# Expert rows of both tables gathered as one 8 KB row, searches and choices in another order, and a changed front, in a hybrid decoder layer on 8 cores

## The chip, the cores and the metric

The kernel runs on the 8 cores of one Trainium2 chip as one program without traffic between the cores. Cores 0 to 3 are one die, cores 4 to 7 the other. The time of a run is in device microseconds of the slowest core. Below, PE is TensorE, DVE is VectorE, ACT is ScalarE, POOL is GpSimd and SP is SyncE, which here only starts plain DMAs.

## What is computed

One decoder layer over 512 tokens and 16 meta tokens, 1024 columns wide, in float32. Cut to what matters:

```python
hn = rms_norm(h, norm1_g)
p = hn @ w_in                        # [c_q 256 | c_kv 128 | k_rope 32 | B 512 | C 512 | u 512]
attn = mla_attention(c_q, c_kv, k_rope, ...)      # 8 heads, causal, low-rank q and kv
conv = B * causal_depthwise_conv3(C * u)
h = h + concat(rms_norm(attn), rms_norm(conv)) @ w_out
x2 = rms_norm(h, norm2_g)
q = x2 @ peer_w_query                # 8 heads x (128 | 128)
s1, s2 = q[..., 0, :] @ keys1.T, q[..., 1, :] @ keys2.T        # 128 scores each
v1, i1 = top_k(s1, 16); v2, i2 = top_k(s2, 16)
best, flat = top_k(v1[:, None] + v2[None, :], 16)
expert = i1[flat // 16] * 128 + i2[flat % 16]
act = gelu(sum(peer_u[expert] * x2)) # a row of 1024 from table u
h = h + sum(softmax(best) * act * peer_v[expert])              # a row of 1024 from table v
y = rms_norm(h, final_g)
```

Each token thus needs 8 heads x 16 = 128 rows of table u and as many of table v, of 4 KB each.

## The kernel before

Each core owns 64 tokens (TOK). It computes keys and values of all 528 positions itself, so that the cores exchange nothing. Every engine runs a program written out by hand, with semaphores between them; what stands first in an engine's program runs first.

**The front.** SP issues all loads in one queue (L295 to L331): gains, then for each of 8 blocks k of 128 columns the activations x and the first weights w_first, constants (identity, pair matrix, a row of counts, ones), rope tables, and the weights of the conv group `w_conv` in 12 pieces of 512 KB (three matrices B, C, u; `load_conv`, L305), with `w_uq` and `w_uk` between them. Then w_out. `wq0`, the query weights of the first pair of heads, is ordered once `q_done` has come; wq1 to wq3 (L331) wait for `gates_done` 2, since they lie where w_conv lay. PE multiplies x by w_first as the blocks arrive, and then fills the waits of the attention chain with the steps of two long products: `conv_cu(k)`, the C and u columns of the own 64 tokens, one in the lower and one in the upper 64 columns of the array, and `conv_b(k)`, where the B column for 64 tokens and the C and u columns for 32 positions of the halo each are computed (48 matmuls of w_conv in all, L342, since PE's matmuls go through one helper `mm`). `scores`, `turn_probs` and the latent product (`lat_done`, four calls of 128 columns, one for each pair of heads) follow, then w_uv, w_out, the residual `h1` and its transposition `hT`.

**The searches.** For each pair p of heads, `search(p)` on PE multiplies hT by wq[p] for side 0 and side 1 (`query`), ACT scales the result to `q_sb` (`take_query`), PE turns it (L587), ACT copies it to `qT`, and PE multiplies by the keys (`score_keys`). DVE's `choose(p)` takes the 8 largest of 128 scores of each side (MAX8 and FIND_INDEX8, `next8`), pairs them, takes the best 8 and looks their expert numbers up (`look_up`, L1020 to L1025, semaphore `chosen`), and then does the same for ranks 9 to 16. A partition of 128 holds a token and one of two heads, so a pair p has 16 rows for each partition and the four pairs make 64 rows.

**The gathers.** POOL (L810 to L819) issues one indirect DMA for each row of u and each row of v, 128 in all, each 128 partitions x 4 KB. They go to a ring of SLOTS = 28 slots of 4 KB a partition. The order is set by the table GATHERS at the top: the 8 rows of u of part 0, u of part 1, v of part 0, u of part 2, v of part 1 and so on (a part is half a pair, PART = 8 rows). A slot of a u row is free when its dot product is done (`u_dotted`), that of a v row when PE has added it (`v_added`).

**The sums.** `dot_rows(n)` on DVE (L1085) multiplies a u row by x2, which stays in PSUM bank pair Q[0], and adds up. After 8 rows ACT applies gelu (`gelu_of`, tile acts), DVE multiplies by the gate (`weigh`, L1095), and ACT writes for each row a diagonal matrix `w_diag` (6 buffers), by which PE multiplies the v row in two halves of 512 columns into one accumulating bank (`add_rows`). The orders on the engines are:

```python
# DVE                                # ACT                       # PE
choose(0); choose(1)                 gelu_of(0); gate_of(2)      search(0) ... search(1); search(2)
dot_rows(0); choose(2); weigh(0)     diag_of(0); take_query(3)   add_rows(part 0); search(3)
dot_rows(1); weigh(1); dot_rows(2)   gelu_of(1); diag_of(1)      add_rows(part 1) ... (part 7)
choose(3); weigh(2); ...             ...
```

At the end ACT sums squares of the result, PE adds the two halves of a token, and y is scaled and stored.

Of the kernel before, what the change touches and what calls it, by code (L numbers as in the profile page):

```python
# [45 lines left out]
WARM_UP = 2  # L46
# [13 lines left out]
SLOTS = 28  # L60
# [10 lines left out]
GATHERS = []  # L71
_parts = [(p, h) for p in range(PAIRS) for h in range(PARTS)]
for _n, _at in enumerate(_parts):
    GATHERS.append(("u", *_at))
    if _n:
        GATHERS.append(("v", *_parts[_n - 1]))
GATHERS.append(("v", *_parts[-1]))


def gather_rows():  # L80

    count = {"u": 0, "v": 0}
    rows = []
    for kind, p, h in GATHERS:
        for j in range(PART * h, PART * (h + 1)):
            rows.append((kind, p, j, count[kind]))
            count[kind] += 1
    return rows


ROWS = gather_rows()
AT = {(kind, n): g for g, (kind, _, _, n) in enumerate(ROWS)}


def build_program(nc):
# [6 lines left out]
    small_d, limit_d = dram("small", (128, NSMALL)), dram("limit", (128, 2, KTILES))  # L102
    x_d = dram("x_cols", (128, KD, L))
    own_d, gain_d = dram("own_split", (128, HALF_D)), dram("final_gain", (2, HALF_D + 128))
    wfirst_d = dram("w_first", (128, KD, FIRST))
    ropek_d, ropeq_d = dram("rope_k", (128, KTILES, 2, ROPE)), dram("rope_q", (TOK, 2, ROPE))
    wuq_d, wuk_d, wuv_d = dram("w_uq", (128, 2, HEADS * (NOPE + ROPE))), dram("w_uk", (128, 4, KVL)), dram("w_uv", (128, HEADS * VDIM))
    wconv_d = dram("w_conv", (3, 128, KD, DC))
    wout_d = dram("w_out", (2, 128, 4, D))
    wq_d, keys_d = dram("w_query", (PAIRS, 128, KD, DC)), dram("keys", (128, 2, NK))  # L110
    u_d, v_d = dram("experts_u", (NK * NK, D)), dram("experts_v", (NK * NK, D))
# [3 lines left out]
    with ctx:  # L115
# [32 lines left out]
        expert = sb(ctx, "expert", [128, PAIRS, TOPK], u32)  # L148
        best = sb(ctx, "best", [128, PAIRS, TOPK])
# [63 lines left out]
        row_max, row_neg = sb(front, "row_max", [128, PAIRS]), sb(front, "row_neg", [128, PAIRS])  # L213
        row_sum, row_inv = sb(front, "row_sum", [128, PAIRS]), sb(front, "row_inv", [128, PAIRS])
# [3 lines left out]
        ring = sb(ctx, "ring", [128, SLOTS, D])  # L218
# [20 lines left out]
        def sem(name):  # L239
# [3 lines left out]
        gains_loaded, small_loaded, own_loaded, keys_gain_loaded = (  # L243
            sem("gains_loaded"), sem("small_loaded"), sem("own_loaded"), sem("keys_gain_loaded"))
# [6 lines left out]
        row_loaded = [sem(f"row_loaded{s}") for s in range(SLOTS)]  # L251
        y_stored = sem("y_stored")
# [41 lines left out]
        def _(sp):  # L294
            sp.dma_start(small[:, 0:NGAINS], small_d[:, 0:NGAINS]).then_inc(gains_loaded, 16)  # L295
            for k in range(KD):
                sp.dma_start(x[:, k, 0:L], x_d[:, k, :]).then_inc(x_loaded[k], 16)  # L297
                sp.dma_start(w_first[:, k, :], wfirst_d[:, k, :]).then_inc(wfirst_loaded[k], 16)  # L298
# [38 lines left out]
        def _(pe):  # L337
# [15 lines left out]
            for k in range(KD):  # L353
# [3 lines left out]
                if k == KD - 1:  # L357
                    last.then_inc(cq_done, 1)
# [839 lines left out]
```

## Time and profile before

| what | us |
|---|---|
| median of 3 runs | 339.01 |
| lowest and highest of them | 337.74, 340.56 |
| span of the profiled execution, slowest core (core 1) | 335.9 |
| span of core 6 in it, slowest of cores 4 to 7 | 318.5 |
| gathers in it: packets of 4 KB and index reads, data | 18432, 67.12 MB |
| plain DMAs in it: packets, data | 6420, 25.12 MB |

The spans run from the first to the last instruction of a core. The profiled execution's own time is not listed apart from its spans; a run's time also holds what lies around the span. A row of a timeline gives start and duration in us, then engine, line, operation, the tile written and those read, and in brackets how long the engine had been idle before it and what ended that. One matmul call in float32 appears as two MATMUL records.

### The profile page before, as it was taken

Reading aid. Unit: us, or ns where it says so; the run is one execution under the profiler, and the core shown is the slowest. Engines: PE = TensorE matmul, PEld = TensorE weight load, DVE = VectorE, ACT = ScalarE, POOL = GpSimd, SP = SyncE. Lnnn points to the kernel's source line nnn. Section 1 sums busy time; section 2 is a strip of 40 time slices with the busy share of each in tenths; the row PEclk is TensorE's granted clock in tenths of the full one; section 3 lists DMA queues with packets and bytes.
Section 4 is the critical chain, followed back from the end, with each engine's and each line's share of the span. In section 5 each row is a group of like instructions: output and inputs, shape, how many; then the busy total and the mean of one; then the engine's idle time right before and its main releaser. Section 6 shows DMA issues by size and latency. Waiting matters only on the chain.

```text
span 335.9 us, 3000 instructions; the slowest of 8 cores (311.7 to 335.9 us)
## 1 busy us (share of the span) xinstructions
PE 189.4 (56%) x992; PEld 85.0 (25%) x992; DVE 148.8 (44%) x452; ACT 66.3 (20%) x173; POOL 120.3 (36%) x132
## 2 busy tenths in 40 slices
PE   6898999999851005710392576037502744442784
PEld 2572434275631004500140321012100210110111
DVE  2634466134370002779970069279900795064001
ACT  2343325131100001141200051023000300210231
POOL 0000000000067740434177137617773677376000
PEclk9999999999995555755596559559955595695999
DMA  7999999379559999639399939999999999999961
GB/s 162 287 272 329 336 352 340 138 240 287 226 162 293 339 318 336 246 120 292 147 263 295 350 111 290 306 333 304 297 319 318 324 323 302 312 323 336 375 259 43
DMA packets 24867, 92.43 MB, mean 275 GB/s; under 512 B 3090, under 2 KB 4498, under 8 KB 24084
## 3 DMA queue, kind: packets, MB, share of 16 engines
q0 software_dynamic: 18432, 67.12, 61.3%
q1 hardware_dynamic: 6420, 25.12, 23.7%
q8 instruction: 8, 0.13, 0.2%
q14 instruction: 7, 0.06, 0.1%
HBM read 91.96 MB, written 0.26 MB: 275 GB/s over the span
## 4 chain that ended last, share of the span: by engine, by line
PE 33%; issue 15%; another core or an unknown queue 13%; DVE 11%; DMA 11%; POOL 8%; SPq 4%; ACT 3%; POOLq 0%; DVEq 0%
PE Q L342 30%; POOL ring L818 8%; DMA ring<-experts_v,expert 6%; DVE ring L1085 5%; DMA w_conv<-w_conv 4%; SPq L297 2%; SPq L298 1%; DVE topi L1017 1%; PE Q L587 1%; ACT L654 1%; PE Q L478 1%; DVE topv L1016 1%; SPq L305 1%; DVE flat L1017 0%
## 5 line engine op out<-in xcount | busy, mean ns | idle before, releaser
L342 PE MATMUL Q<-ring,w_diag 128*64 128x512 f32 x256 | 75.5, 729 | 90.0 <-issue 48.1
L818 POOL DMA_INDIRECT ring<-experts_u,expert x64 | 60.1, 940 | 136.7 <-DVE expert L1025 106.6
L818 POOL DMA_INDIRECT ring<-experts_v,expert x64 | 60.0, 937 | 52.0 <-DVE dots L1085 31.1
L1085 DVE CUSTOM_DVE_ANT_0 ring<-ring,Q 128x1024 f32<-128x1024 f32 x64 | 74.2, 1217 | 6.3 <-DMA ring<-experts_u,expert 4.5
L342 PEld LDWEIGHTS Q<-ring,w_diag 128*64 128x64 f32 x256 | 20.9, 164 | 143.4 <-issue 129.5
L654 ACT ACTIVATE w_diag<-small_t,weight 128x64 f32<-128x64 f32 x64 | 19.2, 341 | 80.4 <-remote 40.2
L342 PE MATMUL Q<-wq,hT 128*64 128x128 f32 x256 | 25.0, 331 | 10.1 <-issue 10.1
L342 PE MATMUL Q<-w_conv,x 128*64 128x512 f32 (+1 forms) x80 | 27.5, 611 | 1.7 <-DMA w_conv<-w_conv 1.5
L1095 DVE SCALAR_TENSOR_TENSOR weight<-acts,gate_inv,gate 128x8 f32<-128x8 f32 x8 | 1.8, 224 | 59.5 <-issue 30.6
L342 PEld LDWEIGHTS Q<-wq,hT 128*64 128x64 f32 x256 | 18.2, 165 | 16.3 <-issue 15.8
L1016 DVE MAX8 topv<-Q 128x8 f32<-128x128 f32 x8 | 2.4, 295 | 37.5 <-PE Q L342 37.2
L342 PE MATMUL Q<-keys_t,qT 128*128 128x128 f32 x16 | 5.4, 436 | 22.1 <-ACT qT L654 21.0
L342 PE MATMUL Q<-w_first_t,x 128*128 128x160 f32 (+2 forms) x96 | 15.0, 329 | 2.9 <-DMA w_first_t<-w_first 2.5
L654 ACT ACT_TABLE_LOAD x10 | 12.8, 1283 | 0.9 <-PEq L1193 0.7
L342 PEld LDWEIGHTS Q<-w_first_t,x 128*128 128x128 f32 (+1 forms) x96 | 10.5, 171 | 8.6 <-issue 6.5
L654 ACT ACTIVATE q_sb<-Q,ss 128x128 f32<-128x128 f32 x8 | 2.9, 367 | 46.4 <-remote 33.2
L587 PE MATMUL Q<-small_t,q_sb 128*128 128x128 f32 x8 | 3.3, 408 | 13.8 <-issue 10.9
L342 PEld LDWEIGHTS Q<-keys_t,qT 128*128 128x128 f32 x16 | 3.4, 265 | 24.3 <-ACT qT L654 22.7
L342 PEld LDWEIGHTS Q<-w_conv,x 128*64 128x64 f32 (+1 forms) x80 | 5.0, 124 | 17.9 <-issue 12.2
L848 DVE TENSOR_SCALAR x<-x,small_t 128x528 f32<-128x528 f32 x8 | 4.0, 495 | 10.3 <-ACT sq L654 10.2
L1117 DVE TENSOR_TENSOR y_gained<-Q,final_gain_rows 128x512 f32<-128x512 f32 x1 | 0.7, 692 | 17.3 <-ACT junk L654 17.3
L654 ACT ACTIVATE sq<-x 128x528 f32<-128x528 f32 x8 | 5.1, 643 | 12.6 <-DMA x<-x_cols 12.6
(184 smaller groups left out, 182.4 us busy)
## 6 DMA issues: line engine op xcount, KB each, us to landing
wq<-w_query SPq DMA_DIRECT2D x4, 2048.0 KB, 19.7
w_conv<-w_conv SPq DMA_DIRECT2D x12, 512.0 KB, 16.6
x<-x_cols SPq DMA_DIRECT2D x8, 264.0 KB, 7.4
w_out_conv<-w_out SPq DMA_DIRECT2D x1, 2048.0 KB, 23.5
w_out_att<-w_out SPq DMA_DIRECT2D x1, 2048.0 KB, 26.2
w_first_t<-w_first SPq DMA_DIRECT2D x8, 208.0 KB, 7.2
ring<-experts_u,expert POOLq DMA_INDIRECT x64
ring<-experts_v,expert POOLq DMA_INDIRECT x64
```

The source lines that it names most:

```text
L297: sp.dma_start(x[:, k, 0:L], x_d[:, k, :]).then_inc(x_loaded[k], 16)
L298: sp.dma_start(w_first[:, k, :], wfirst_d[:, k, :]).then_inc(wfirst_loaded[k], 16)
L305: sp.dma_start(w_conv[n][:, ks, :], wconv_d[n][:, ks, :]).then_inc(wconv_loaded[n][h], 16)
L342: return nc.tensor.matmul(out, lhsT, rhs, start=start, stop=stop)
L478: nc.tensor.transpose(bank(2, 0)[:, 128 * t:128 * (t + 1)], probs[:, i % 2, 128 * t:128 * (t + 1)], ident)
L587: nc.tensor.transpose(bank(3, 0)[:, 128 * side:128 * (side + 1)], q_sb[:, side, :], ident).then_inc(query_turned, 1)
L654: return nc.scalar.activation(to, src, f, **kw)
L818: nc.gpsimd.indirect_dma_start(ring[:, g % SLOTS, :], None, u_d if kind == "u" else v_d, bass.IndirectOffsetOnAxis(ap=expert[:, p, j:j + 1 ...
L848: V.tensor_scalar(x[:, k, 0:L], x[:, k, 0:L], vec(V_G1, k), None, ALU.mult).then_inc(x_ready, 1)
L1016: chain(V.max(vals, values))
L1017: return V.max_index(idx, vals, values)
L1085: last = V.tensor_tensor_reduce(out=ring[:, g % SLOTS, :], in0=ring[:, g % SLOTS, :], in1=Q[0][:, :], scale=1.0, scalar=0.0, op0=ALU.mult, ...
```

## The change

- **Joint rows.** The tables u and v are stored side by side, one row of 8 KB for each expert. One gather brings both halves; the ring has SLOTS = 14 slots of 8 KB. The slot is free when its v half has been added. There are 62 joint gathers. Of the last two rows (TAIL) the u halves come first, then the v half of the last but one, then the last v half in two quarters; their indices are worked out by DVE in four small instructions.
- **Groups.** The 64 rows form seven groups of 8, then 4, 2 and 2.
- **Order.** DVE does choose(0), dots of group 0, weigh(0), choose(1), dots of group 1, weigh(1), choose(2) and so on. PE does search(0), search(1), group 0, search(2), group 1, search(3), the rest. ACT follows in the same order.
- **First row.** The best pair is the top of both sides, so DVE computes its expert from the two first indices, and POOL gathers it ahead of the other seven (`top_chosen`).
- **Search.** PE does the whole query product of both sides before it turns them; q_sb is turned into the same PSUM banks; in search(0) DVE copies side 0 of qT.
- **Front.** x_cols, w_first and w_conv are laid out so that each piece loaded is contiguous. The constants are made on the chip: two iotas on POOL, four instructions on DVE ahead of the first scaling of x. The first x piece is loaded before the gains; w_uq before the second pieces of w_conv. Every other k step of the first product has its narrow matmuls behind the wide ones. Two steps of conv_cu move behind the scores. conv_b's 64-column matmul becomes two of 32 columns. The latent product takes two pairs of heads in one call of 256 columns. There are four warm-up matmuls instead of two, and one more before the last group.

The core of the diff:

```diff
-SLOTS = 28
+ROWS = PAIRS * TOPK
+SLOTS = 14
+TAIL = 2
+GROUPS = [(a, a + PART) for a in range(0, ROWS - PART, PART)]
+GROUPS += [(ROWS - PART, ROWS - 4), (ROWS - 4, ROWS - TAIL), (ROWS - TAIL, ROWS)]
...
-        ring = sb(ctx, "ring", [128, SLOTS, D])
+        ring = sb(ctx, "ring", [128, SLOTS, 2 * D])
...
-                for t in range(KTILES - 1):
-                    to = bank(0, t // 3)[:, (t % 3) * (KVL + ROPE):(t % 3 + 1) * (KVL + ROPE)]
-                    last = mm(to, x[:, k, 128 * t:128 * (t + 1)], w_first[:, k, QL:], k == 0 and t % 3 == 0, k == KD - 1 and t >= 2)
+                for narrow in (k % 2 == 1, k % 2 == 0):
...
-                    mm(bank(3, 1)[0:TOK, :], x[:, k, HALO:OWN], w_conv[2][:, k, :], k == 0, k == KD - 1)
+                    for a in (0, QUAD):
+                        mm(bank(3, 1)[a:a + QUAD, :], x[:, k, HALO + a:HALO + a + QUAD], w_conv[2][:, k, :], k == 0, k == KD - 1)
...
-            conv_cu(range(0, 3))
+            conv_cu(range(0, 2))
...
-            conv_cu(range(7, KD))
+            conv_cu(range(5, KD))
...
+            for n in range(len(GROUPS)):
+                add_rows(n)
+                if n < 2:
+                    search(n + 2)
+                if n == len(GROUPS) - 2:
+                    keep_warm(HALF_D)
...
+            nc.gpsimd.iota(column[:, :], [[1, 128]], base=0, channel_multiplier=0).then_inc(counted, 1)
+            nc.gpsimd.iota(distance[:, 0, :], [[1, 128]], base=128, channel_multiplier=-1).then_inc(counted, 1)
+            for n in range(ROWS - TAIL):
+                p, j = row_at(n)
+                if n == 0:
+                    pool.wait_ge(top_chosen, 1)
+                elif n == 1 or j % PART == 0:
+                    pool.wait_ge(chosen, n // PART + 1)
+                if n >= SLOTS:
+                    pool.wait_ge(v_added, n - SLOTS + 1)
...
+                if p == 0:
+                    chain(last)
+                    with nc.allow_low_precision(reason="whole numbers below NK * NK"):
+                        V.scalar_tensor_tensor(expert[:, p, 0:1], topi[:, 0, 0:1], float(NK), topi[:, 1, 0:1], ALU.mult, ALU.add).then_inc(top_chosen, 1)
...
-            choose(1)
-            invert_gate(0)
-            invert_gate(1)
             dve.wait_ge(x2_done, 1)
...
+            for n in range(len(GROUPS)):
                 dot_rows(n)
+                if n in (0, 2, 4, 6):
+                    invert_gate(n // 2)
+                weigh(n)
+                if n < 3:
+                    choose(n + 1)
```

On PE, from the first scores to the first turned probabilities (w_conv,x is conv_cu in the 64-column form and conv_b where 32 stands; a row's shape is stationary columns or rows x moving columns), before:

```order
L342 MATMUL Q<-k_ropeT,q_ropeT 128x264 x2
L342 MATMUL Q<-w_conv,x 64x512 x3
L342 MATMUL Q<-w_conv,x 32x512 x2
L342 MATMUL Q<-w_conv,x 64x512
L342 MATMUL Q<-w_conv,x 32x512 x2
L478 MATMUL Q<-small_t,probs 128x128 x4
```

and changed:

```order
L347 MATMUL Q<-k_ropeT,q_ropeT 128x264 x2
L347 MATMUL Q<-w_conv,x 64x512 x6
L347 MATMUL Q<-w_conv,x 32x512 x8
L486 MATMUL Q<-small_t,probs 128x128 x4
```

Two steps of conv_cu (four matmuls) have moved here, and each of conv_b's two steps has four matmuls of one form.

On DVE, behind the last look-up of choose(0) in the changed kernel and of choose(1) before (ring,dots is a row's dot product; rows of it that repeat are left out), before:

```order
L1025 TENSOR_REDUCE expert<-hit 128x8
L1077 RECIPROCAL gate_inv<-gate_sum 128x1 x2
L1085 ISA ring,dots<-ring,Q 128x1024
...
L1016 MAX topv<-Q 128x8
...
L1095 SCALAR_TENSOR_TENSOR weight<-acts,gate_inv,gate 128x8
```

and changed:

```order
L1058 TENSOR_REDUCE expert<-hit 128x8
L1122 ISA ring,dots<-ring,Q 128x1024
...
L1115 RECIPROCAL gate_inv<-gate_sum 128x1
L1130 SCALAR_TENSOR_TENSOR weight<-acts,gate_inv,gate 128x8
L1049 MAX topv<-Q 128x8
```

The weight of a group now stands right behind its dots, and the next choice (it begins with MAX) behind the weight.

On POOL, the gathers, before:

```order
L818 DMA ring<-experts_u,expert 128x1024 x16
L818 DMA ring<-experts_v,expert 128x1024 x8
L818 DMA ring<-experts_u,expert 128x1024 x8
L818 DMA ring<-experts_v,expert 128x1024 x8
```

and changed:

```order
L818 ISA
L818 IOTA column 128x128
L819 IOTA distance 128x128
L828 DMA ring<-experts,expert 128x2048 x62
L838 DMA ring<-experts,half_row 128x1024 x3
L845 DMA ring<-experts,quarter_row 128x512 x2
```

128 issues have become 67, behind two iotas.

## Rows read from the trace of the kernel before

**Rows 1.** The cores' spans, with the mean granted TensorE clock.

```profile
core 1: 335.9 us, clock 0.771
...
core 6: 318.5 us, clock 0.814
```

**Rows 2.** Waits of core 1: us in total, times, longest us.

```profile
ACT w_diag L654 <- remote: 40.2, 6, 11.3
...
ACT q_sb L654 <- remote: 33.2, 2, 20.6
```

**Rows 3.** Stretches of core 6: busy us by engine, PEclk, DMA share, GB/s.

```profile
5.00:60.00 55.00, 51.38 (x268) 26.13 (x268) 28.26 (x85) 20.51 (x48) 0.00 (x0) 1.00 0.99 314
60.00:70.00 10.00, 10.00 (x49) 4.37 (x48) 1.07 (x9) 2.52 (x6) 0.00 (x0) 1.00 0.50 169
70.00:85.00 15.00, 14.97 (x146) 9.65 (x146) 6.09 (x16) 3.08 (x10) 0.00 (x0) 1.00 1.00 297
85.00:100.00 15.00, 13.21 (x152) 9.33 (x152) 10.07 (x57) 2.86 (x9) 6.28 (x7) 1.00 0.58 176
100.00:290.00 190.00, 71.93 (x316) 20.24 (x312) 101.41 (x271) 30.49 (x83) 114.12 (x122) 0.71 1.00 324
290.00:300.00 10.00, 6.83 (x20) 1.31 (x20) 1.73 (x5) 1.87 (x6) 0.00 (x0) 0.72 0.89 298
300.00:310.00 10.00, 8.61 (x32) 1.58 (x32) 0.00 (x0) 3.28 (x8) 0.00 (x0) 1.00 0.27 109
```

**Rows 4.** DMA queues of core 6: packets, MB, share of 16 engines' span.

```profile
q0 software_dynamic: 18432, 67.12, 64.9%
q1 hardware_dynamic: 6420, 25.12, 25.2%
```

**Rows 5.** Timeline of core 6: wq issues, a search's MAX8, the first gather.

```profile
65.70 1.28 SPq L331 DMA_DIRECT2D wq<-w_query  x3
...
88.78 0.30 DVE L1016 MAX8 topv<-Q 128x8 f32<-128x128 f32 x1 [1.54 <-PE Q L342]
...
91.89 1.07 POOL L818 DMA_INDIRECT ring<-experts_u,expert  x1 [91.44 <-DVE expert L1025]
```

**Rows 6.** Timeline of core 6: ACT's table load and PE's transposes of cqn.

```profile
26.18 1.28 ACT L654 ACT_TABLE_LOAD   x1
...
28.97 0.34 PE L409 MATMUL Q<-small_t,cqn 64*128 64x64 f32 x2
```

**Rows 7.** PE of core 6 from 52.7 to 58.7 us by form: busy, mean ns.

```profile
L342 PE MATMUL Q<-w_conv,x 128*64 128x512 f32 x6 | 3.2, 618 | 0.0
L342 PE MATMUL Q<-w_conv,x 128*32 128x512 f32 x12 | 3.2, 605 | 0.0
```

**Rows 8.** Timeline of core 6: two calls of the latent product.

```profile
68.49 1.06 PE L342 MATMUL Q<-pT,c_nat 128*128 128x128 f32 x8
...
69.89 1.16 PE L342 MATMUL Q<-pT,c_nat 128*128 128x128 f32 x8
```

**Rows 9.** Groups of core 6 from 100 to 300 us: busy, mean ns | idle before.

```profile
L1085 DVE CUSTOM_DVE_ANT_0 ring<-ring,Q 128x1024 f32<-128x1024 f32 x64 | 76.5, 1219 | 55.9 <-DMA ring<-experts_u,expert 55.3
...
L818 POOL DMA_INDIRECT ring<-experts_v,expert x64 | 60.1, 939 | 34.0 <-issue 14.0 <-DVE dots L1085 13.0 <-PE Q L342 7.0
...
L654 ACT ACTIVATE w_diag<-small_t,weight 128x64 f32<-128x64 f32 x59 | 18.9, 344 | 130.1 <-PE Q L342 129.5 <-DVE weight L1095 0.6
```

**Rows 10.** Timeline of core 6: gelu and weight of the first part.

```profile
117.79 0.30 ACT L654 ACTIVATE acts<-dots,ss 128x8 f32<-128x8 f32 x1 [8.31 <-DVEq L1089]
...
127.28 0.22 DVE L1095 SCALAR_TENSOR_TENSOR weight<-acts,gate_inv,gate 128x8 f32<-128x8 f32 x1
```

**Rows 11.** Timeline of core 6: the last row's matmuls.

```profile
312.73 1.08 PE L342 MATMUL Q<-ring,w_diag 128*64 128x512 f32 x4 [0.17 <-DMA ring<-experts_v,expert]
```

**Rows 12.** Stretches of core 1, columns as in rows 3.

```profile
130.00:150.00 20.00, 10.46 (x81) 7.90 (x77) 13.01 (x56) 5.19 (x12) 6.14 (x7) 0.59 0.60 207
160.00:200.00 40.00, 22.51 (x110) 10.32 (x112) 17.02 (x48) 7.30 (x23) 16.73 (x18) 0.63 0.73 237
```

More of the change, by code:

```diff
@@ L67, with row_at, group_at, landed @@
 NSMALL = V_ONE + 1
[L71 to L92, printed above, removed]
+GROUPS = [(a, a + PART) for a in range(0, ROWS - PART, PART)]
+GROUPS += [(ROWS - PART, ROWS - 4), (ROWS - 4, ROWS - TAIL), (ROWS - TAIL, ROWS)]
+def row_at(n):
+    return n // TOPK, n % TOPK
+def group_at(n):
+    first, last = GROUPS[n]
+    return first // TOPK, slice(first % TOPK, (last - 1) % TOPK + 1)
+def landed(n):
+    return 16 * (n // SLOTS + 1)
 def build_program(nc):
@@ L251, in build_program @@
         row_loaded = [sem(f"row_loaded{s}") for s in range(SLOTS)]
+        tail_loaded = [sem(f"tail_loaded{i}") for i in range(TAIL - 1)]
+        last_loaded = [sem(f"last_loaded{h}") for h in range(2)]
         y_stored = sem("y_stored")
@@ L416, in _ @@
             last.then_inc(c_turned, 1)
-            conv_cu(range(3, 4))
             pe.wait_ge(wuq_loaded, 16)
@@ L433, in _ @@
             nc.tensor.transpose(bank(0, 1)[:, META:2 * META], parts_of(k_parts[meta, 4]), ident[meta, meta]).then_inc(k_turned, 1)
-            conv_cu(range(4, 5))
+            conv_cu(range(2, 3))
             pe.wait_ge(q_copied, 1)
@@ L439, in _ @@
             last.then_inc(q_turned, 1)
-            conv_cu(range(5, 6))
+            conv_cu(range(3, 4))
             pe.wait_ge(wuk_limit_loaded, 32)
@@ L448, in _ @@
             last.then_inc(q_lat_done, 1)
-            conv_cu(range(6, 7))
+            conv_cu(range(4, 5))
             pe.wait_ge(q_rotated, 1)
@@ L756, in take_query @@
                     act(q_sb[:, side, :], bank(2, side)[:, 0:128], ACT.Copy, scale=ss2[:, 2:3]).then_inc(query_ready, 1)
+                for side in range(0 if p else 1, 2):
+                    n = 2 * p + side
                     sc.wait_ge(query_turned, n + 1)
@@ L759, in take_query @@
                         sc.wait_ge(keys_scored, n - 1)
[L760 removed]
+                    act(qT[:, side, :], bank(2, side)[:, 128:256], ACT.Copy).then_inc(queryT_ready[side], 1)
             def gate_of(p):
@@ new lines, in _ @@
+            halves_d = experts_d.rearrange("e (h d) -> (e h) d", h=2)
+            pool.wait_ge(halves_ready, 1)
+            for h in range(2):
+                for i in range(TAIL - h):
+                    n = ROWS - TAIL + i
+                    if h == 0:
+                        pool.wait_ge(v_added, n - SLOTS + 1)
+                    nc.gpsimd.indirect_dma_start(ring[:, n % SLOTS, D * h:D * (h + 1)], None, halves_d,
+                                                 bass.IndirectOffsetOnAxis(ap=half_row[:, h, i:i + 1], axis=0)).then_inc(
+                                                     tail_loaded[i] if h else row_loaded[n % SLOTS], 16)
@@ L821, in _ @@
+            quarters_d = experts_d.rearrange("e (h d) -> (e h) d", h=4)
+            for h in range(2):
+                at = D + HALF_D * h
+                nc.gpsimd.indirect_dma_start(ring[:, (ROWS - 1) % SLOTS, at:at + HALF_D], None, quarters_d,
+                                             bass.IndirectOffsetOnAxis(ap=quarter_row[:, h:h + 1], axis=0)).then_inc(last_loaded[h], 16)
         @block.vector
```

239 lines of the change are left out of this document (114 added, 125 removed).

## The prediction

> **What bounds the kernel now.** I read the spans of the cores first, then the stretches of one core with their DMA share, then the timeline at the places where that share drops. The time shown is the slowest core's, 339.01 us as a median of 3. In the profiled execution core 1 spans 335.9 us and core 6, the slowest of the other die, 318.5 us [rows 1]. The waits of core 1 say why: ACT stands for 73.4 us (40.2 + 33.2) on something the profile can't name [rows 2]; the waits of core 6 have no such entry. I take that as a disturbance of one die in this execution and work on core 6. Its 318.5 us and the 20.5 us that I take to lie around the span (the profile does not show that part) make the 339.0 against which the sum is made.
>
> On core 6 the DMA engines are the bound [rows 3]. Their share is 0.99 to 1.00 from 5 to 60 us, from 70 to 85, and from 100 to 290. It is lower in two stretches: (1-0.50) x 10 = 5.0 us from 60 to 70, and (1-0.58) x 15 = 6.3 from 85 to 100. Together that is 11.3 us of idle transfer time. Two things open it. The three remaining wq loads are issued at 65.70, once conv_b is through, when most of what was ordered before has landed; and the first gather is issued at 91.89, when the wq loads have drained [rows 5]. From 100 to 290 us no engine holds the transfers up: DVE is busy 101 of 190 us, PE 72.
>
> **The change, part by part.** *Bytes.* A joint row carries what a u and a v row carried, so the gathers stay at 67.12 MB. What each packet costs can be read at two sizes: q0 has 64.9% of 16 engines' span for 67.12 MB, 49.3 us a MB, and q1, mostly in larger packets, 25.2% for 25.12 MB, 51.1 us a MB [rows 4]. Larger packets are no cheaper, so I take 0 for the 8 KB rows; the ends are -3% (some -6 us) and +3%. The constants' 385 columns of 128 x 4 bytes, 197 KB, at 314 GB/s are 0.6 us saved.
>
> *Front.* PE is busy 51.4 of the 55 us from 5 to 60, and all of 60 to 70, so it sets when conv_b ends. (a) One change of matmul form per k step less. No row separates it; I put 0.1 us each, between 0 and 0.2: 0.8 us. (b) The transposes of cqn start at 28.97, behind the third conv_cu step, though ACT's table load ended at 27.46 [rows 6]. Without that step the transposes are done when ACT is free; with w_uq in place early I put 1.6 us. Steps that move behind the scores cost what they gave. (c) In conv_b the 6 matmuls of the 64-column form are busy 3.2 us and the 12 of the 32-column form also 3.2 us: twice as many in the same time, so two of 32 columns run side by side and the 64-column one runs alone [rows 7]. One k step is 2.0 us. If four of 32 columns run together it is 1.0, and 8 steps save 7.9 us. No row shows four at once; the other end is two and two, 0 saved. I take four, since the pair already shows that unequal streams overlap fully. (d) The latent product in two calls of 256 columns instead of four of 128: one call takes 1.4 to 1.5 us start to start (68.49 to 69.89) [rows 8]; I put 2.2 on a wide one, between 1.4 and 2.8, so 5.7 becomes 4.4, 1.3 us less. The sum is 11.6 us. (e) In the first search the DVE takes over one copy, PE finishes both sides' products before it turns them, and MAX8 of side 1 moves from 88.78 to about 88.0. The first row then needs only the two top indices: 0.7 us for the second index search, 0.2 for the added instruction. So its gather is issued at 89.0 instead of 91.89, 2.9 us earlier; the second row follows 2 us later [rows 5]. With (a) to (d) that is 77.4.
>
> *What of it counts.* The DMA engines don't gain 14.5 us, they gain their idle time. With conv_b done some 10 us sooner, at about 56, the wq loads queue behind what by its share is at work until about 65. Three of 2.1 MB at 297 to 324 GB/s end at 84 to 86, and the gathers are issued at 77.4, on a queue that isn't empty. The stretches close: 11.3 + 0.6 = 11.9 us. With some 2 us from an issue to its data, the front has about 5 us to spare (84.3 - 79.4). This cover also hides POOL's two iotas, for which DVE now waits ahead of its first scaling of x. No iota is in the trace; the nearest row is a gather issue of 0.94 us. The bounds are 0 and, should they hold the first scaling for over 5 us, each us beyond that; I take 0. Two more warm-up matmuls lie in the same cover.
>
> *Searches.* Before, DVE does choose(1) ahead of the first dots, and choose(2) ahead of weigh(0): acts at 117.79, weight at 127.28 [rows 10]. On core 6 the 28 slots cover that, since the share stays 1.00, so moving both is worth 0 there.
>
> *The new wait.* A slot now comes free only when its v half has been added. POOL's issue of row n+14 waits for PE's row n, and behind it wait all later gathers. When row 7 of a group lands, 6 rows are still queued: 6 x 1.05 MB at 324 GB/s is 19.4 us. The chain to the next data is a dot 1.2, gelu 0.3, weight 0.2, w_diag 0.35, PE 1.1 (twice that at 1.2 GHz), POOL 0.94 and about 2 to the data [rows 9 to 11], with the waits between them about 8.5 us. It fits, at 0; cost starts above 19.4.
>
> *Tail.* The last v landing is followed by one row's matmuls, 1.08 us [rows 11]. Afterwards the last u lands, then 4 KB and two 2 KB pieces: two row times, 2.5 us. From that u: dot 1.3, gelu with its wait 0.5, weight 0.35, two w_diag 0.7, then PE 2 x 1.08, or 2 x 2.1 if the clock is at 1.2 GHz: 5.0 to 7.0. Minus 2.5 and 1.08 this costs 1.4 to 3.4; I take 2.3, since PE idles between groups and was granted 0.71 from 100 to 290.
>
> Sum: 339.0 - 11.9 + 2.3 = 329.4 us.
>
> *Weighing a rule.* The row of conv_b shows pairs only [rows 7]. The Trainium skill (TensorEngine Tiling, Tiling Modes) says that 128 x 32 mode has four independent tiles, and that a change of mode drains the array. By that rule the sum is 329.4, by pairs alone 332.3 (rival B). The trace agrees in that 64 and 32 columns don't overlap.
>
> **The rivals.**
> A. *Engines end level.* The share falls to 0.89 and 0.27 in the stretches after 290 [rows 3]: some engines are through before 300, the last at about 312.7 [rows 11]. What was left at 290 is 8.9 + 2.7 + about 0.5 = 12 us of all 16, so level they would end at 302, 10 us sooner. A ring of 14 rows holds the leaders back; if that, or half as many descriptors, lets the last engine catch up, I put 7 of the 10: 322. Against it: a leader's idle time helps the last only if they share a limit. The Trainium skill (DMA: Bandwidth & Descriptors, Latency and other measured facts) guesses that two of 16 engines are slower for the ports of the software descriptor rings; by it half the descriptors would narrow the spread.
> B. *conv_b stays in pairs.* The front gains 7.9 less, has 5 to spare, and is 2.9 late: 332.3.
> C. *The runs look like core 1, not core 6.* Then the DMA share of 0.60 over 20 us and 0.73 over 40 [rows 12] is lost time, 8.0 + 10.8 = 19 us, behind searches that stand ahead of dots and weights. Half of it comes back: 329.4 - 10 = 319.
> D. *The change brings only words.* The gather data come at 79 to 84 beside the wq loads and both slow down, the tail costs its full 3.4 and the rate drops by 3%: 339.0 - 11.9 + 3.4 + 6 = 336.5, no change to speak of.
> E. *Slower: the ring of joint rows runs dry.* The chain from a group's last landing to the next issue would have to exceed 19.4 us; each us above costs 1 us in 7 groups. The gain of 9.6 is gone at 20.8 us, and at 23 the time is 329.4 + 25 = 354. For it: ACT waits up to 11.3 us at a w_diag on core 1 [rows 2]. Against it: on core 6 the pieces sum to 8.5.
>
> **How the numbers follow.** My forecast 0.55, A 0.15, B 0.08, C 0.07, D 0.08, E 0.07. About 1% (3.4 us) is what a measurement of this kernel can tell from no change. Faster: forecast, A, B and C, 0.85; same: D, 0.08; slower: E, 0.07. The range goes from C and the better part of A, 318, to D, 336; E and some of D stay outside.
>
> **What would show each step.** In the changed profile of an undisturbed core: DMA share 0.95 or more in every stretch from 5 us to the last issue; conv_b's 32-column matmuls at 1.0 us per k step; the first gather issued at 76 to 80 us; the three wq loads landing after it; spans near 309. The gathers take 49 us a MB, and POOL's waits end on PE without the share falling. The forecast is wrong if the share shows gaps of some us once per group (E), if the first gather comes after 84 us (B, or iotas that end late), or if the engines' last landings lie within 5 us (A).

## The result and the profile after

The changed kernel takes 293.57 us (median of 4 runs, 293.17 to 293.99), the kernel before 339.23 (4 runs, 337.74 to 340.56): a ratio of 0.8616, with a 95% interval of 0.8556 to 0.8675. That is 45.7 us less. The prediction was 329.4, with a range from 318 to 336: the direction was right, the size far off, 35.8 us too high. Single executions show a die some 10 us late; the medians hold these too, and they are not the lag treated below, which stands in every execution of the kernel before whose spans are listed.

The spans of the cores come first; before, cores 1 and 6 stood at 335.9 and 318.5 [rows 1].

```profile
core 0: 291.5 us, clock 0.761
core 1: 292.2 us, clock 0.761
core 2: 289.6 us, clock 0.773
...
core 6: 291.3 us, clock 0.751
```

Both dies now end together. The run with this profile took 293.99 us, 1.8 more than its longest span, and in every other run with listed spans this difference is 1.7 to 2.0 us. So nothing like 20.5 us lies around a span. By this the profiled execution of the kernel before took 335.9 + 1.8 = 337.7 us, the fastest of its runs (337.74), and 1.3 less than the 339.0 of the sum. Of the 20.5 us, 17.4 was the lag of core 1, on the late die, behind core 6.

The stretches of core 6 answer to [rows 3] (the columns are the same):

```profile
5.00:60.00 55.00, 52.43 (x336) 31.48 (x337) 30.08 (x96) 22.48 (x53) 0.00 (x0) 1.00 0.98 314
60.00:70.00 10.00, 9.97 (x98) 6.09 (x99) 4.66 (x13) 1.78 (x6) 0.00 (x0) 1.00 1.00 324
70.00:85.00 15.00, 12.40 (x158) 9.36 (x154) 9.46 (x52) 4.09 (x11) 6.32 (x7) 0.97 0.98 328
85.00:100.00 15.00, 1.00 (x5) 0.61 (x4) 4.92 (x8) 1.80 (x3) 7.00 (x8) 0.53 0.99 331
100.00:275.00 175.00, 83.52 (x366) 30.91 (x368) 96.03 (x272) 30.15 (x88) 49.70 (x53) 0.64 0.99 335
275.00:280.00 5.00, 4.75 (x16) 1.12 (x12) 2.46 (x4) 0.29 (x2) 0.00 (x0) 0.74 0.97 313
280.00:285.00 5.00, 3.30 (x12) 0.98 (x14) 2.81 (x6) 1.87 (x7) 0.00 (x0) 1.00 0.42 161
285.00:291.00 6.00, 2.01 (x10) 0.58 (x6) 1.21 (x3) 2.83 (x6) 0.00 (x0) 1.00 0.12 44
```

The two idle stretches around 65 and 90 us are closed. The end is shorter too: from 275 us to the end of the span the transfers idle 0.15 + 2.9 + 5.3 + 0.3 = 8.6 us, where from 290 us on they idled 16.4 before (28.5 us to the end of that span, less the 12.1 us of work that the prediction counted there). POOL is busy 49.7 of 175 us, where it was 114.1 of 190. Its longest wait in total is the new one, for a slot that PE has to free:

```profile
POOL ring L828 <- PE Q L347: 106.0, 29, 20.2
```

Core 6 was the core with the widest end before. In the last 30 us of a span the transfers idled 16.2 us on core 6 and 10.8, 11.7 and 13.5 on the other cores of its die; now they idle 8.4 to 9.0 on these four. The 7.8 us are core 6's own, and some 2 to 5 us what its neighbours gain. The DMA queue of the gathers, beside [rows 4]:

```profile
q0 software_dynamic: 9520, 67.11, 68.3%
q1 hardware_dynamic: 6276, 24.92, 27.0%
```

The same 67.11 MB now take 68.3% of 291.3 us = 199.0 us of all 16 engines; before they took 64.9% of 318.5 = 206.7. So on core 6 8 KB packets are 7.7 us cheaper. The plain loads went from 80.3 to 78.7.

The front of core 6: conv_b's matmuls, the wq issues, the first two gathers.

```profile
47.20 2.78 PE L347 MATMUL Q<-w_conv,x 128*32 128x512 f32 x24
...
53.52 1.58 SPq L336 DMA_DIRECT2D wq<-w_query  x3
...
75.95 1.09 POOL L828 DMA_INDIRECT ring<-experts,expert  x1 [74.70 <-DVE expert L1075]
78.24 0.94 POOL L828 DMA_INDIRECT ring<-experts,expert  x1 [1.20 <-DVE expert L1058]
```

24 matmul records are three k steps, so one takes 0.93 us: four 32-column matmuls run side by side. The first gather is issued at 75.95 instead of 91.89.

The spans of the two dies no longer differ, but what happens inside them does. This is `search(1)` on PE, on core 1 and then on core 6:

```profile
78.22 3.16 PE L347 MATMUL Q<-wq,hT 128*64 128x128 f32 x53
82.42 0.34 PE L347 MATMUL Q<-wq,hT 128*64 128x128 f32 x2 [1.03 <-issue]
...
94.19 0.37 PE L347 MATMUL Q<-wq,hT 128*64 128x128 f32 x1 [1.83 <-issue]
```

```profile
78.48 3.71 PE L347 MATMUL Q<-wq,hT 128*64 128x128 f32 x64
```

The same 64 matmul records take 3.7 us on core 6 and over 16 on core 1, where PE starts one each 0.7 to 2.2 us and waits for nothing but its own issue. On cores 0, 2 and 3 they take 10.4, 8.9 and 14.8 us, on cores 4 to 7 always 3.7. POOL of core 1 issues its first 14 gathers from 75.7 to 93.6 us, here the first and the last of them:

```profile
75.70 1.09 POOL L828 DMA_INDIRECT ring<-experts,expert  x1 [74.44 <-DVE expert L1075]
...
92.64 0.94 POOL L828 DMA_INDIRECT ring<-experts,expert  x1 [0.27 <-issue]
```

The slow pace begins some 6 us after the first of them and ends 3 to 4 us after the last. The granted clock, 0.56 on core 1 from 82 to 98 us, doesn't make it: a single record still takes only 0.34 to 0.46 us, and the time lies in the idle stretches between them. The experiments turn on this.

### The profile page after: what moved, and what is told of

The parts are those of the page before. It is cut to its first block, busy times and chain, and to the rows that moved or that the text cites. A ratio compares the mean times of both kernels' runs of the same rounds, so it can differ in the third digit from the quotient of the medians.

```text
span 292.2 us, 2953 instructions; the slowest of 8 cores (289.6 to 292.2 us)
## 1 busy us (share of the span) xinstructions
PE 178.5 (61%) x994; PEld 85.2 (29%) x994; DVE 154.1 (53%) x465; ACT 67.6 (23%) x174; POOL 63.8 (22%) x73
## 3 DMA queue, kind: packets, MB, share of 16 engines
q0 software_dynamic: 9520, 67.11, 68.0%
## 4 chain that ended last, share of the span: by engine, by line
DMA 51%; PE 34%; DVE 5%; ACT 3%; POOL 3%; issue 2%; DVEq 0%
DMA ring<-experts,expert 51%; PE Q L347 32%; DVE ring L1122 3%; POOL ring L828 3%; ACT w_diag L667 1%; PE Q L486 1%; ACT acts L667 1%; DVE weight L1130 1%; PE Q L411 0%; DVE topi L1050 0%; PE Q L562 0%; ACT junk L667 0%; ACT L667 0%; PE Q L460 0%; PE Q L439 0%
## 5 line engine op out<-in xcount | busy, mean ns | idle before, releaser
L347 PE MATMUL Q<-ring,w_diag 128*64 128x512 f32 x256 | 79.5, 788 | 91.9 <-ACT w_diag L667 91.9
L1122 DVE CUSTOM_DVE_ANT_0 ring<-ring,Q 128x1024 f32<-128x1024 f32 x64 | 77.2, 1220 | 89.0 <-DMA ring<-experts,expert 84.8
L828 POOL DMA_INDIRECT ring<-experts,expert x62 | 58.5, 943 | 190.7 <-PE Q L347 105.6
L347 PE MATMUL Q<-wq,hT 128*64 128x128 f32 x256 | 21.3, 295 | 11.9 <-issue 11.9
L667 ACT ACTIVATE acts<-dots,ss 128x8 f32<-128x8 f32 (+2 forms) x10 | 3.0, 299 | 106.7 <-DVEq L1125 106.7
L347 PEld LDWEIGHTS Q<-wq,hT 128*64 128x64 f32 x256 | 16.9, 147 | 16.5 <-issue 16.5
L347 PE MATMUL Q<-w_conv,x 128*32 128x512 f32 (+1 forms) x96 | 16.6, 600 | 0.0
L347 PE MATMUL Q<-junk 128*128 128x512 f32 x8 | 5.9, 911 | 1.5 <-DVE junk L863 1.5
L347 PEld LDWEIGHTS Q<-w_conv,x 128*32 128x32 f32 (+1 forms) x96 | 4.9, 118 | 6.0 <-issue 3.7
L1122 DVE DVE_READ_ACCUMULATOR2_ANT dots<- 128x1 f32 x64 | 5.3, 83 | 0.0
L347 PE MATMUL Q<-cT,q_lat 128*128 128x264 f32 x16 | 4.4, 399 | 0.0
## 6 DMA issues: line engine op xcount, KB each, us to landing
w_out_att<-w_out SPq DMA_DIRECT2D x1, 2048.0 KB, 28.5
w_uq_t<-w_uq SPq DMA_DIRECT2D x1, 768.0 KB, 11.7
```

Of the source, the lines that this page charges most:

```text
L347: return nc.tensor.matmul(out, lhsT, rhs, start=start, stop=stop)
L667: return nc.scalar.activation(to, src, f, **kw)
L828: nc.gpsimd.indirect_dma_start(ring[:, n % SLOTS, :], None, experts_d, bass.IndirectOffsetOnAxis(ap=expert[:, p, j:j + 1], axis=0)).then_i ...
L1122: V.tensor_tensor_reduce(out=ring[:, i % SLOTS, 0:D], in0=ring[:, i % SLOTS, 0:D], in1=Q[0][:, :], scale=1.0, scalar=0.0, op0=ALU.mult, op ...
```

## The experiments

Runs on other chips show the kernel before at 335.1 to 339.4 us, so times are also given as a ratio to the kernel before on the same chip (medians of 4 to 11 runs each). Which die is the slowed one differs from chip to chip.

**The order alone.** Theory S: the slowed die costs time because the searches stand ahead of dots and weights. In the kernel before:

```diff
 # PE
-            search(2)
-                if n == 0:
-                    search(3)
+                if n < 2:
+                    search(n + 2)
 # DVE
-            choose(1)
...
+                dot_rows(n); weigh(n)
+                if n < 3:
+                    choose(n + 1)
```

> The kernel before, with only the order of searches and choices changed: DVE does choose(0), dots, weight, then choose(1) and so on; PE adds the first two parts before search(2) and search(3); ACT follows. Front, 28 slots and 4 KB gathers stay. Theory S: on cores 0 to 3 the searches stall while POOL issues its burst of gathers, and this costs time only because choices stand ahead of dots and weights. Then cores 0 to 3 come down to the spans of cores 4 to 7, 318 us, and the run takes about 321 us. Rival R: the stalls come from the number of gathers issued (128), wherever the searches stand; then the die 0 spans stay near 335 and the run at 336 to 339.

Measured 348.33 us, ratio 1.040: slower, which neither theory gives. The undisturbed cores 0 to 3 end at 310 to 316 us, as in the kernel before on this chip; the others at 328 to 344. On core 7 `search(2)` runs from 141.83 to 180.7 us, on core 0 from 139.11 to 143.8. Its last records on core 7, and what waited for it:

```profile
172.21 0.37 PE L342 MATMUL Q<-wq,hT 128*64 128x128 f32 x1 [2.54 <-issue]
174.39 0.37 PE L342 MATMUL Q<-wq,hT 128*64 128x128 f32 x1 [1.81 <-issue]
...
176.76 0.37 ACT L653 ACTIVATE q_sb<-Q,ss 128x128 f32<-128x128 f32 x1 [40.12 <-remote]
```

The wait for something unnamed that I had read on core 1 [rows 2] has a content here: ACT waits for PE's product, and PE gets on at one instruction each 1.5 to 2.9 us. It lies in a burst of 28 gathers, issued from 135.7 to 168.5 us. Theory S falls. From here on the theory is M: while POOL issues gathers, PE of one die is slow.

**The front alone.** The kernel before with the diff's parts for layouts, constants, loads, `conv_cu`, `conv_b`, latent product and warm-up.

> The kernel before with the changed front alone (layouts, constants made on the chip, order of loads, conv_cu steps, conv_b in four 32-column matmuls, wide latent product, warm-up), without the changes to search, order, groups and gathers. My prediction's step: the first gather comes about 11.6 us earlier (at 80 us), the two stretches with a low DMA share close and cores 4 to 7 end some 9 to 11 us sooner, at 308 us. If the die 0 stalls are untouched, the run takes 339 - 10 = 329 us. Rival: the stalls on die 0 swallow the gain, and the run stays within 3 us of 339.

Measured 322.76 us (ratio 0.963), 12.3 us less: what the prediction gave for the idle stretches. The undisturbed cores 0 to 3 end at 297.6 to 303.4 us, the others at 314.8 to 320.0: a lag of 18 us stays (medians of the dies 317.5 and 299.0).

**Joint rows alone.** The changed kernel with the old front and the old order.

> The counterpart of the front-only run: joint 8 KB rows with the ring of 14, the new groups, tail and search, but the front of before and the old order of searches and choices. Theory M with the trace's other terms: 8 KB packets 8 us, engines that end together 7 us, and most of the 17 us lag of the slowed die, since its burst is 14 gathers and not 28; the front's idle stretches stay. By the run with the old order (ratio 0.889) plus 12 us for the front: ratio 0.925, 310 to 315 us. If the gain needed the new front: over 325 us.

Measured 312.49 us, ratio 0.924, within the 310 to 315 expected. The lag is 9.5 us (medians of the dies 309.5 and 300.0).

**Joint rows and new front, old order.** In the changed kernel `search(2)` stands behind `search(1)`, `choose(1)` ahead of the first dots and so on.

> The changed kernel with the order of searches and choices of before: search(1), search(2) ahead of the first group on PE, choose(1) ahead of the first dots, choose(2) ahead of the first weight, choose(3) ahead of the third, ACT accordingly. Theory S: the die 0 stalls now cost again; cores 0 to 3 end 8 to 17 us behind cores 4 to 7, run 302 to 311 us. Rival R (half as many gathers already cures it): 293 to 297 us, both dies alike.

Measured 297.94 us, ratio 0.889. Cores 0 to 3 end at 285.4 to 287.8 us, as the changed kernel's own cores did on another chip (285.4 to 286.8); cores 4 to 7 at 293.6 to 295.9. So on the undisturbed die the order is worth nothing, and on the other some 8 us; the changed kernel did not run on this chip, so this rests on the ratios (0.889 and 0.861). The two runs before this one add up to it: 12.3 and 25.7 are 38.0 us, and both together bring 37.1. Once the bursts are short the new order helps, with 4 KB gathers it hurts.

**Two gathers for a row.** In the changed kernel, both into one slot and on one semaphore:

```diff
-                nc.gpsimd.indirect_dma_start(ring[:, n % SLOTS, :], None, experts_d,
+                nc.gpsimd.indirect_dma_start(ring[:, n % SLOTS, 0:D], None, u_d,
...
+                nc.gpsimd.indirect_dma_start(ring[:, n % SLOTS, D:], None, v_d,
```

> The changed kernel with each joint row fetched by two gathers of 4 KB, one from each table, into the same slot and counted on the same semaphore, so that order, ring and waits stay and only the size of a packet (and the number of issues) changes. If the 8 KB packets are what made the gathers cheaper (47.4 against 49.3 us of one engine a MB), the gathers cost 7.8 us more, run 301 to 302 us; if the even ending of the engines also comes from them, 7 more, 308 to 309 us. If order and ring did both, 294 us. Rival R (the number of issues makes the stalls): die 0 behind die 1 by over 5 us.

Measured 318.74 us, ratio 0.951: the median core of the slowed die ends 16 us behind that of the other (312.4 and 296.5). `search(1)` takes 39 us on core 7. The undisturbed cores of this run and of the one with the old order, on the same chip, differ by the packets (and by the order, worth nothing on that die): all transfers of the gathers take 203.1 us against 196.2 (medians of cores 0 to 3), and the spans are 296.5 and 286.7. So the packets are worth some 10 us there, 6.9 in the transfers and 3.7 in the idle time of the last 30 us (11.7 against 8.0).

**The changed kernel again, and POOL held.** In the first run nothing is changed, in the next two POOL waits at its sixth gather until the searches at hand are through (`pool.wait_ge(keys_scored, 4)`, or 6 with the old order).

> The changed kernel itself, once more, as the measure for the three kernels beside it on the same chip and for the earlier one with the old order (297.9 us). Theory M: while POOL issues gathers back to back, PE (and ACT) of the cores of one die get their instructions slowly, from some 6 us after the burst begins until it is over; the changed kernel's burst is short and search(1) alone stands in it. 292 to 295 us, both dies within 3 us of each other.

> The changed kernel with one wait more on POOL: the sixth gather (row 5) waits until search(1) is through. Theory M: search(1) now runs at full pace on both dies (PE through with it by about 86 us, instead of 98 on the slowed die), no gap in the transfers since five rows are 16 us of data, and the total stays at 292 to 295 us, because the order of the changed kernel needs search(1) late. Rival T (the transfers themselves slow PE, not the issues): search(1) still takes 15 us on one die.

> The changed kernel with the old order of searches and choices, and one wait more on POOL: the sixth gather waits until search(1) and search(2) are through. Theory M: the slowed die loses its 8 us against the other; both dies at 286 to 289 us, run 288 to 291 us. Rival T: one die stays 8 us behind, run 297 to 300 us.

Measured 289.02 (ratio 0.861), 289.26 (0.862) and 291.05 us (0.867), the last where the old order without the hold stood at 0.889. Core 1 of the held kernel:

```profile
77.64 3.06 PE L347 MATMUL Q<-wq,hT 128*64 128x128 f32 x52
81.72 0.38 PE L347 MATMUL Q<-wq,hT 128*64 128x128 f32 x2 [1.02 <-issue]
82.47 0.27 PE L347 MATMUL Q<-wq,hT 128*64 128x128 f32 x1 [0.38 <-issue]
83.22 1.31 PE L347 MATMUL Q<-wq,hT 128*64 128x128 f32 x9 [0.48 <-issue]
```

POOL stopped at 82 us, and from 83.2 PE is at full pace, though the transfers go on. So the transfers themselves (rival T) don't slow it.

**POOL held in the kernel before.** `pool.wait_ge(keys_scored, 6)` at the ninth gather.

> The kernel before with one wait more on POOL: the ninth gather waits until search(1) and search(2) are through. Nothing else is changed. Theory M: the first choices and dots come some 20 us earlier on the slowed die, whose cores end 5 to 15 us sooner; run 322 to 332 us against 335 to 339. Rival T: a wait more can only cost: 335 to 342 us.

Measured 332.74 us (ratio 0.991), 0.7 us above the end of what M expected. On core 1 PE stands still until 103.08, 2.6 us after POOL's eighth gather is out, and then does both searches in 14 us:

```profile
91.64 2.84 PE L342 MATMUL Q<-wq,hT 128*64 128x128 f32 x48
103.08 0.44 PE L587 MATMUL Q<-small_t,q_sb 128*128 128x128 f32 x1 [8.61 <-issue]
...
108.39 4.67 PE L342 MATMUL Q<-wq,hT 128*64 128x128 f32 x48
```

The next 30 gathers follow from 117.3 to 153.6 us as one burst, and the search that starts at 153.8 is slow in turn, up to 177: the hold moves the loss more than it removes it.

**Four small parts.** conv_b's B product as one 64-column matmul; the last two rows whole; a ring of 10; pairs of gathers paced (`row n` waits until row n-4 has landed, in the kernel with two gathers).

> The changed kernel with conv_b's B product as one 64-column matmul again, as before. By the prediction four 32-column matmuls save 7.9 us of PE in front of the wq loads, of which 5 us is slack: 2.9 us slower than the changed kernel (ratio to before 0.861 + 0.009 = 0.870). By the trace of the changed kernel the transfers ordered before land at 57.4 us and the wq issues would come at 61.5: a gap of 5 to 6 us, ratio 0.877 to 0.879. If the front no longer decides: 0.861.

> The changed kernel with the last two rows as joint 8 KB rows like the others (groups of 4, 2 and 2 stay). The last row's dot then stands behind the last landing: dot 1.2, gelu 0.5, weight 0.3, two w_diag 0.6, two rows of PE 1.9, in all 4.5 us behind it against 1.7 in the changed kernel. Expected 2.6 us slower, ratio to before 0.861 + 0.008 = 0.869. Rival: no difference, since the engines end unevenly by more than that.

> The changed kernel with 10 slots of 8 KB instead of 14. When the last row of a group lands only two rows (6.4 us of data) are queued instead of six (19 us); from that landing to the next issue the trace shows 4.7 us, and 3 more to its data: 7.6 us. By the price of my rival E the ring now runs dry by 1 to 4 us in each of 7 groups: 7 to 28 us slower, 297 to 320 us, with a dip of the DMA share once per group. If the wait were free at any size: 289 to 294 us.

> The kernel with two gathers of 4 KB for each row (318.7 us), with one more rule on POOL: row n is issued when row n-4 has landed, so the same number of gathers is issued, but in step with the data (a pair every 3.2 us) and not in bursts of 28 and 16. Theory M (bursts slow the other engines of one die): search(1) on that die falls from 39 us to under 15, its lag of 17 us behind the other die to under 8, run 300 to 308 us. Rival N (the number of gathers does it): 316 to 321 us, lag unchanged.

*conv_b:* 300.88 us, ratio 0.886, so 8.7 us above 0.861 x 339.4 = 292.2. Both idle stretches are back, on core 6:

```profile
60.00:65.00 5.00, 5.00 (x19) 1.32 (x20) 0.00 (x0) 0.82 (x2) 0.00 (x0) 1.00 0.30 121
65.00:70.00 5.00, 5.00 (x24) 3.61 (x23) 1.72 (x10) 1.21 (x3) 0.00 (x0) 1.00 0.84 269
70.00:85.00 15.00, 14.74 (x152) 9.64 (x150) 6.09 (x18) 3.15 (x10) 0.00 (x0) 1.00 0.99 324
85.00:90.00 5.00, 5.00 (x59) 3.26 (x60) 4.55 (x26) 0.95 (x2) 2.10 (x3) 1.00 0.15 38
```

3.5 + 0.8 + 0.15 + 4.25 = 8.7 us. The wq loads are issued at 63.96 instead of 53.52 and the first gather at 86.39 instead of 75.95.

*Tail:* 297.59 us, ratio 0.877, some 5 us above the changed kernel's ratio, where 2.6 was expected. The changed kernel did not run on that chip, so only the sign is sure. The idle time of the last 30 us says about 3 us: 11.9 against 8.6 in the changed kernel (medians of all cores). On core 6 the last row lands ahead of 283.65 and PE ends 4.2 us later, at 287.89, near the 4.5 that the pieces summed to.

*Ring:* 320.27 us, ratio 0.944, 28 us slower. The DMA share of core 0, once per group:

```profile
100.00:110.00 10.00, 0.00 (x0) 0.00 (x0) 3.69 (x6) 0.00 (x0) 0.00 (x0) 0.50 0.97 329
110.00:120.00 10.00, 7.08 (x26) 2.27 (x28) 8.47 (x48) 2.54 (x9) 3.61 (x4) 0.69 0.52 193
120.00:130.00 10.00, 7.85 (x73) 5.43 (x69) 6.81 (x15) 0.76 (x3) 4.09 (x5) 0.83 0.99 293
130.00:140.00 10.00, 1.19 (x5) 0.74 (x5) 3.62 (x7) 3.50 (x6) 0.00 (x0) 0.66 0.98 317
140.00:150.00 10.00, 8.22 (x28) 2.55 (x30) 8.81 (x50) 2.54 (x9) 3.90 (x5) 0.66 0.72 257
```

The 28 us are the upper end of the 7 to 28 that were expected. So the chain at a group's end is real, and 14 slots hide it.

*Pacing:* 309.32 us, ratio 0.911 against 0.951. The medians of the dies are 304.2 and 304.6, the lag of 16 us is gone, and `search(1)` takes 10 to 14 us on cores 0 to 3. That is M's forecast, against a rival by the mere number. But the lag closes from both sides: the slowed die ends 8 us sooner than with two gathers unpaced (312.4), the undisturbed one 8 us later (296.5), on another chip.

**The kernel before, paced.** Gather g waits until gather g-8 has landed.

> The kernel before with one rule more on POOL: gather g is issued when gather g-8 has landed. Nothing else is changed. Theory M: no burst over 8 gathers, the slowed die's lag of 17 us falls under 6, run 318 to 326 us (ratio 0.94 to 0.96). Rival: the lag has another cause and stays; the rule can then only cost, 335 to 345 us.

Measured 334.59 us, ratio 0.989, cores 0 to 3 at 322 to 331 and the others at 311 to 315. The lag stays, against M's number. But the rule made no silence: a 4 KB gather's data take 1.6 us, and from 91.4 to 123.3 us core 1 still issued 24 gathers, one each 1.4 us. This run could not decide between M and the packets' size; the last experiment does.

**The front's slack.** The changed kernel once more, and with row 0 waiting for its group.

> The changed kernel once more, as the measure for the run beside it. Ratio to before 0.861, as in both runs so far.

> The changed kernel, in which row 0 is gathered with the other seven of its group (POOL waits for all eight numbers; the DVE instruction for the first stays). The first gather is issued 2.3 us later. By my prediction the front has 5 us to spare here: no difference. By the trace of the changed kernel the last wq load lands at 77.1 us and the first gather's data come at 78.5: every us later is lost, 2.3 us slower (ratio +0.007).

Measured 290.5 us (ratio 0.859; runs 290.0 to 290.8) and 291.17 (0.861; 290.8 to 292.5). On core 6 the first gather is issued 2.8 us later (77.55 against 74.78) and the second 1.9, and this costs 0.7 us: most of it is hidden, as the prediction had it for this place.

**Only POOL's issues doubled.** Each joint gather of the changed kernel is followed by one of 16 bytes a partition, which nothing reads:

```diff
+                nc.gpsimd.indirect_dma_start(crumbs[:, n, :], None, crumbs_d,
+                                             bass.IndirectOffsetOnAxis(ap=expert[:, p, j:j + 1], axis=0)).then_inc(crumb_loaded, 16)
```

> The changed kernel, in which each of the 62 joint gathers is followed by a second gather of 16 bytes a partition into a buffer that nothing reads. The data stay joint rows of 8 KB, POOL issues as often as in the run with two 4 KB gathers a row (bursts of 28 and 16). Theory M (POOL's issuing slows the other engines of one die): search(1) takes over 25 us on that die against 3.4 on the other, and the die ends 8 to 20 us behind; on the other die only the small packets cost, some us. Rival (the lag comes with 4 KB packets): both dies alike, search(1) on one of them 10 to 20 us as in the changed kernel.

Measured 311.51 us, ratio 0.928: 22 us slower. The cores' spans:

```profile
core 0: 290.3 us, clock 0.779
...
core 3: 290.6 us, clock 0.782
core 4: 305.4 us, clock 0.765
...
core 7: 308.3 us, clock 0.759
```

On cores 0 to 3 the extra gathers cost little: the changed kernel's cores end at 285.4 to 292.2 us on other chips. The others lag 15 us, as they did with 4 KB gathers. `search(1)` on core 7, from 77.70 to 117, and on core 0:

```profile
101.59 0.37 PE L350 MATMUL Q<-wq,hT 128*64 128x128 f32 x1 [2.54 <-issue]
104.50 0.37 PE L350 MATMUL Q<-wq,hT 128*64 128x128 f32 x1 [2.54 <-issue]
...
116.16 1.10 PE L350 MATMUL Q<-wq,hT 128*64 128x128 f32 x6 [1.10 <-issue]
```

```profile
78.48 3.71 PE L350 MATMUL Q<-wq,hT 128*64 128x128 f32 x64
```

The joint gathers, their order and their data are those of the changed kernel, but the small gathers have packets too:

```profile
q0 software_dynamic: 11504, 67.24, 68.6%
```

That is 1984 more than the changed kernel's 9520; with two gathers of 4 KB it was 18448. So a lag of 15 us comes back with twice the issues and a fifth more packets, and the lag follows POOL's issuing, not the packets' size. Whether it is the issuing itself or the small transfers that each issue brings is told apart only by the held run, where PE was at full pace while earlier gathers still moved their data.

## Why the prediction was wrong, and where it was right

**The base (missed, 16.5 us).** I summed on core 6 and put 20.5 us around its span. I took core 1's waits [rows 2] for a disturbance of one execution. They are in every run of the kernel before: the lag of one die. Between cores 1 and 6 it went from 17.4 to 0.9 us. By the medians of the dies, joint rows alone take it from some 16 to 9.5 us, since 67 gathers in place of 128 halve the time in which POOL issues; the new order takes the rest, but only with joint rows: alone it made the lag larger. Rival C named the loss and gave half of it back; its reason, searches ahead of dots and weights, holds for the other half, and only once the rows are joint.

**The end (missed, 10.1 us).** I forecast 2.3 us more for the tail; measured by the idle time at the end of core 6 it is 16.4 - 8.6 = 7.8 less. Part of this is luck of the core: I summed on the one with the widest end, and its neighbours gain 2 to 5 us. Rival A's mechanism was at work: the engines end within some 5 us of each other, which my forecast gave only 0.15. The new front alone, with 28 slots and its old table, spreads its end over 15 us (core 0):

```profile
275.00:280.00 5.00, 4.79 (x16) 0.69 (x12) 0.00 (x0) 1.04 (x3) 0.00 (x0) 0.72 0.83 305
280.00:285.00 5.00, 4.23 (x18) 0.79 (x16) 0.00 (x0) 1.39 (x4) 0.00 (x0) 1.00 0.35 141
285.00:290.00 5.00, 4.26 (x20) 0.79 (x16) 0.00 (x0) 1.83 (x3) 0.00 (x0) 1.00 0.11 46
```

On the undisturbed cores of that chip the transfers idle 15.5 us of the last 30 with the new front alone, 11.7 with the ring, groups and tail of the changed kernel and two 4 KB gathers a row, and 8.0 with 8 KB gathers. So ring, groups and tail bring about half, and the larger packets the other half. The number of gathers is not it, since with the 16-byte gathers core 0's DMA share is still 0.95 from 275 to 280 us and 0.20 in the next 5. The Trainium skill (DMA: Bandwidth & Descriptors, Latency and other measured facts) guesses at the descriptor rings' ports behind two slower engines; by it fewer descriptors should narrow the spread. The trace agrees in direction (11.7 to 8.0 us, with 9520 packets in place of 18448), but doesn't show the ports; and the paced run, with all its 4 KB packets, idles only 8.7 and 9.8 us (medians of its dies), so the packets alone don't decide it.

**The gathers' price (missed, 7.7 us).** From the gathers' 4 KB packets and the plain loads, at about the same price a MB, I took 0 for 8 KB, with 3% either way. It was 3.7% cheaper, and 3.4% between the two runs on one chip (203.1 and 196.2 us). The plain loads were no measure of larger packets: they are other traffic, and of their 6420 packets only some 780 have 8 KB or more. The Trainium skill (DMA: Bandwidth & Descriptors, Why small descriptors are slow (HBM only)) names a fixed 3 cycles a packet beside beats of 32 bytes, an estimate of 259 against 2 x 131 cycles, or 1%; the trace agrees in sign only.

**The idle stretches (right, 10 for 11.3 us).** The front alone gave 12.3 us. conv_b takes 0.93 us a k step (1.0 forecast), and the first gather comes at 75.95 (77.4 forecast, just outside 76 to 80). Rival B falls. The Trainium skill's rule of four independent tiles (TensorEngine Tiling, Tiling Modes) stands beside it: the trace agrees, with 0.93 us where the pairs took 2.0.

**The front's slack (missed, cancels above).** I had the wq loads landing at 84 to 86 us and 5 us to spare, so that conv_b in pairs would cost 2.9. It cost 8.7. What failed is that I counted the slack once, at the first gather: conv_b's end moves the wq issues and the first gather alike, so the idle time opens twice, 4.3 us ahead of the wq loads and 4.4 ahead of the gathers' data. At the gathers there is slack: on core 6 of the changed kernel the wq loads land at 71.7, 77.1 and 86.0 us (18.2, 23.2 and 31.5 after their issues) and the first gather at 87.3, and making it 2 to 3 us later costs 0.7. The 77.1 us that I expected for the last wq load was the landing of the second.

**The new wait (right).** POOL waits 106.0 us on PE and the DMA share stays 0.99. With 10 slots it costs 28 us, by the mechanism of rival E.

**The moved searches (right where it was said).** Nothing on the undisturbed die; on the other 9 us with joint rows, and a loss of 13 with 4 KB gathers, which I had not seen.

The parts add up: base 16.5, end 10.1, gathers 7.7, other loads 1.0, less 1.3 for the stretches, and 1.3 because the sum set the spans of a run of 337.7 us against a median of 339.0: 35.3 of 35.8 us. The split between base and end is that of core 6, whose span and end were both the longest of its die.

## What to carry to other kernels

Before a die's or a core's lag is set aside as a disturbance, ask whether every run has it. The time against the spans tells: all runs here took 1.7 to 2.0 us more than their longest span, so a sum on a core that ends 17.4 us sooner leaves that much unexplained. Where one engine's records come one by one with nothing to wait for, look at what POOL does at that moment; fewer, larger gathers, or a pause in POOL's issues while other engines have short instructions to do, bring the pace back. And a shortened step has to be followed to each issue that waits for it, since the same 10 us can be lost at two places.

## What the runs showed of the hardware

On the four chips of the experiments, and in the first profiles of both kernels, one die starts short matmuls on PE at one each 0.7 to 2.9 us, instead of 64 records in 3.7 us, while POOL issues gathers at one each 1.2 us; the other die never did in a kept trace. It begins some 4 to 8 us after the first issue. It ends later, the longer the burst was: 1.3 us after 5 issues, 2.6 after 8, 3 to 4 after 14 and 7 after 28, as if something had to be worked off. Doubling the issues with 16-byte gathers takes `search(1)` on that die's cores from 9 to 16 us to 21 to 40; the data transfers alone don't cause it. Which shared part of the chip this goes through is open, and so is why it is one die. On core 1 of the kernel before, ACT too started its copy 20.8 us late, after PE's transposition had been recorded as done; whether ACT or PE's signal was late can't be told from the rows.
